# A decoder layer's chunked mLSTM on eight cores: transposes and gate product of the normalised numerators placed behind the second projection of a step

### What does this kernel compute?

```python
# per prompt: T = 16 meta + 2048 tokens; per sample sequence: 8 tokens; 4 heads of 256
u_a, z_a, q, k, v, o, z_b, i_pre, f_pre = jnp.split(rms_norm(h, norm_w) @ w_in, cuts, axis=-1)
y_a = mixed(u_a) * pool_scale * silu(z_a)          # causal pooling branch
# mLSTM, chunk by chunk, state (C, n, m)
s   = einsum('bhtd,bhsd->bhts', q, k) * W
num = inter * (q @ C) + s @ v
qn  = inter * (q @ n) + sum(s)
ht  = num / maximum(abs(qn), exp(-m_t))
C_new = decay * C + (w_end * k)^T v
# behind it
hn  = (ht - mean(ht)) * rsqrt(var(ht) + EPS) * mhln_w
y_b = hn * sigmoid(o) * silu(z_b)
y   = h + concatenate([y_a, y_b]) @ w_out          # then a final rms_norm
```

### What was edited?

`pe_H5` and `dve_H5` of the chunk of two steps before are emitted directly behind the second unit of fill (TensorE) and the first output addition (VectorE), ahead of `pe_NR`, `pe_U`, `pe_T1` and of `dve_stats`, `dve_U`, `dve_T2`, where they stood at the end of the step. The order of uses in `bank_table` follows. The sample part (SC), once for each head, stays at the end.

```diff
--- before.py
+++ after.py
@@ -213,6 +213,10 @@
                 rotate([("vk", h, t)], range(2))
                 seq.append((("S", h, t), 2))
         rotate(after, range(2))
+        if s >= 2:
+            h2, t2 = step_of(s - 2)
+            if t2 >= 1 and h2 < 4:
+                seq.append((("ph", h2, t2), 2))
         if s >= 1:
             h1, t1 = step_of(s - 1)
             if h1 < 4:
@@ -226,8 +230,6 @@
                     seq.append((("US", h1, t1 - 1), 7))
         if s >= 2:
             h2, t2 = step_of(s - 2)
-            if t2 >= 1 and h2 < 4:
-                seq.append((("ph", h2, t2), 2))
             if t2 == 16:
                 seq.append((("ph", h2, SC), 2))
     for j in (15, 16):
@@ -1313,6 +1315,10 @@
                         pe_S(pe, h, t)
                 for u in after:
                     pe_unit(pe, u)
+                if s >= 2:
+                    h2, t2 = step_of(s - 2)
+                    if t2 >= 1 and h2 < 4:
+                        pe_H5(pe, h2, t2)
                 if s >= 1:
                     h1, t1 = step_of(s - 1)
                     if h1 < 4:
@@ -1326,8 +1332,6 @@
                             pe_T1(pe, h1, t1 - 1)
                 if s >= 2:
                     h2, t2 = step_of(s - 2)
-                    if t2 >= 1 and h2 < 4:
-                        pe_H5(pe, h2, t2)
                     if t2 == 16:
                         pe_H5(pe, h2, SC)
             for j in (15, 16):
@@ -1423,6 +1427,10 @@
                 for use in fill_of(s)[0]:
                     if use[0] == "out":
                         dve_out_add(dve, use[1], 0)
+                if s >= 2:
+                    h2, t2 = step_of(s - 2)
+                    if t2 >= 1 and h2 < 4:
+                        dve_H5(dve, h2, t2)
                 if s >= 1:
                     h1, t1 = step_of(s - 1)
                     if h1 < 4:
@@ -1442,8 +1450,6 @@
                     dve_out_norm(dve, s - 57)
                 if s >= 2:
                     h2, t2 = step_of(s - 2)
-                    if t2 >= 1 and h2 < 4:
-                        dve_H5(dve, h2, t2)
                     if t2 == 16:
                         dve_H5(dve, h2, SC)
             dve_out_norm(dve, 13)
```

### Where does the old version spend its time?

The page is one execution under the profiler, slowest core; times in us unless marked ns, Lnnn a source line. Parts: engine busy times, 40 slices in busy tenths (PEclk is TensorE's granted clock), DMA queues, the critical chain, the costliest instruction groups (busy, mean ns, idle before and its releaser), DMA issues.

```text
span 870.4 us, 15520 instructions; the slowest of 8 cores (858.5 to 870.4 us)
## 1 busy us (share of the span) xinstructions
PE 743.8 (85%) x4528; PEld 385.5 (44%) x4528; DVE 434.5 (50%) x1009; ACT 300.3 (35%) x637; POOL 120.1 (14%) x255
## 2 busy tenths in 40 slices
PE   1998899999899999989999889999768778778763
PEld 1644444545345555545554545555323333333321
DVE  2855355264625665546655556544533454353542
ACT  3643323333225444444444444444321221211111
POOL 2520000000001221111221121110111011011120
PEclk9999899999999999999999999999878988898998
DMA  8994030133053235327252573422557222433484
GB/s 214 266 190 86 3 59 2 26 51 67 19 101 70 73 76 130 88 41 168 73 122 86 74 102 118 107 65 64 119 95 223 73 96 74 146 88 106 122 49 169
DMA packets 51889, 84.81 MB, mean 97 GB/s; under 512 B 5190, under 2 KB 40130, under 8 KB 51794
## 3 DMA queue, kind: packets, MB, share of 16 engines
q1 hardware_dynamic: 46338, 64.41, 27.6%
q0 software_dynamic: 5472, 19.42, 14.9%
HBM read 75.83 MB, written 27.85 MB: 119 GB/s over the span
## 4 chain that ended last, share of the span: by engine, by line
PE 57%; DVE 21%; issue 10%; DMA 8%; ACT 2%; DVEq 1%; POOL 1%; SPq 0%; ACTq 0%; POOLq 0%
PE ps L656 33%; PE ps L1228 10%; DVE reg_a L1134 4%; DVE reg_a L1097 4%; DMA yT<-xp 3%; DVE yT L1199 3%; DMA xnT<-xp 3%; DVE stt L1149 2%; PE ps L941 2%; PE ps L676 2%; DVE xnT L1262 2%; PE ps L1076 2%; PE ps L960 2%; DVE xnT L1244 2%; PE ps L992 2%
## 5 line engine op out<-in xcount | busy, mean ns | idle before, releaser
L656 PE MATMUL ps<-xnT,wslot 128*128 128x512 bf16 (+2 forms) x1920 | 392.1, 353 | 9.1 <-ACT reg_a L772 4.9
L656 PEld LDWEIGHTS ps<-xnT,wslot 128*128 128x128 bf16 x1920 | 169.0, 99 | 177.7 <-issue 23.7
L1228 PE MATMUL ps<-wslot,yT 128*128 128x512 bf16 x544 | 146.6, 426 | 50.6 <-DVE yT L1199 23.6
L1149 DVE BATCH_NORM_STATS2 stt<-ps 128x6 f32<-128x256 f32 x68 | 29.3, 431 | 175.2 <-PE ps L1076 175.2
L1228 PEld LDWEIGHTS ps<-wslot,yT 128*128 128x128 bf16 x544 | 55.4, 107 | 130.2 <-issue 89.1
L1167 POOL TENSOR_TENSOR stt<-stt,mhalf 128x1 f32<-128x1 f32 x68 | 37.3, 549 | 468.8 <-DVE stt L1160 468.8
L1184 ACT ACTIVATE reg_a<-ps,stt 128x256 bf16<-128x256 f32 x68 | 38.2, 563 | 111.3 <-POOL stt L1169 111.3
L871 DVE SCALAR_TENSOR_TENSOR yT<-ps,cst,yT 128x512 bf16<-128x512 f32 (+1 forms) x40 | 26.5, 670 | 64.4 <-ACT yT L781 59.7
L1007 DVE SCALAR_TENSOR_TENSOR reg_a<-ps,EX,cst 128x128 bf16<-128x128 f32 x68 | 23.9, 351 | 66.1 <-PE ps L992 53.3
L960 PE MATMUL ps<-wslot,xnT 128*128 128x256 bf16 (+1 forms) x432 | 56.0, 273 | 0.4
L982 ACT ACTIVATE reg_a<-ps,EX 128x256 bf16<-128x256 bf16 (+1 forms) x68 | 32.0, 471 | 50.4 <-PE ps L964 50.4
(11 more groups left out here) (165 smaller groups left out, 798.7 us busy)
## 6 DMA issues: line engine op xcount, KB each, us to landing
reg_a<-sC SPq DMA_DIRECT2D x64, 256.0 KB, 3.6
C_sample<-reg_a SPq DMA_DIRECT2D x64, 256.0 KB, 2.7
wslot<-wi POOLq DMA_DIRECT2D x28, 512.0 KB, 9.9
yT<-xp SPq DMA_DIRECT2D x16, 512.0 KB, 12.4
xnT<-xp SPq DMA_DIRECT2D x16, 512.0 KB, 10.5
y_prompt<-xnT SPq DMA_DIRECT2D x16, 512.0 KB, 5.5
wslot<-wo POOLq DMA_DIRECT2D x8, 512.0 KB, 9.9
C_prompt<-reg_a SPq DMA_DIRECT2D x4, 256.0 KB, 8.9
```

The costliest lines, as they stand in the source:

```text
L656: ins = pe.matmul(out=ps[:, bank, 0:n], lhsT=wt[:, k, f0:f0 + 128], rhs=xnT[:, k, c0:c0 + n], start=(k == 0), stop=(k == 7))
L1149: dve.bn_stats(out=s[:, 0:6], in_=ps[:, bank, 0:256]).then_inc(*tick("dve_st", i, 0))
L1228: ins = pe.matmul(out=ps[:, bank, :], lhsT=yT[:, ic, c0:c0 + 128], rhs=wt[:, o0:o0 + 512], start=(ic == 0), stop=(ic == 15))
```

### How fast was the old version?

| what | value |
|---|---|
| time, median of 3 runs | 864.57 us (864.43 to 864.6) |
| the profiled execution: span of its slowest core (core 5) | 870.4 us |
| spans of the eight cores in it | 858.5 to 870.4 us |
| PE busy | 743.8 us (85%) |
| DVE busy | 434.5 us (50%) |
| ACT busy | 300.3 us (35%) |
| chain that ended last, by engine | PE 57%, DVE 21%, issue 10%, DMA 8% |

### What was predicted before the run?

From step 55 on a ring through TensorE and VectorE, not one engine's work, was taken to bound the step; 864.6 - 19 - 13 - 2 + 2 = 832.6, rounded to 833 us, 8 times in 10 between 818 and 848.

### What happened to the run time?

Change in run time: -6.9%.

The changed kernel takes 804.25 us (median) where the kernel before took 864.43 us in the same comparison: ratio 0.9306, 95% interval 0.9286 to 0.9327, or 60 us less. One of the five runs of the changed kernel took 900.21 us, with the cores of one die at a lower granted clock, and stands outside the ratio.

A forecast was written before the change was run, and what follows sets the result against it.

The forecast's parts named there:

- both waits would go: Output product's wait for the gate product, 23.6 us in 14 waits, goes; of the scores' 15.0 us in 29, 13 go.
- The scores' term: Earlier heads: projection of scores waits for the gate product over bank 2, 15.0 us in 29 waits; 13 us should go.
- The clock's term: Stretch from step 55 on, granted clock 0.89: fewer pauses may raise it, taken as 2 us gained.
- The wait in the output steps: From step 55 on: output product's 23.6 us wait for the gate product goes, a fifth returns, 19 us gained.
- a longer wait for the addition: Output steps: a fifth of the removed 23.6 us returns here, as VectorE's ring is only 0.6 us shorter.
- The 2 us feared in steps without a second projection: Few steps lacking a second projection: transposes now wait for VectorE's scores, some 2 us expected back.
- The way to a slower time: Transposes wait for VectorE's scores: 0.3 us in some 65 steps, no output gain, 884 us; slower by over 0.2%: 0.04.

### Why was the prediction wrong by half of the gain?

**What the time came from, outright.** The product of the turned numerators with the gates (the gate product) was the last work of VectorE in a step (step 17 h + t takes chunk t of head h, and from 55 on the output product runs beside it), and TensorE waited for it in two places of nearly every step: the scores of the next step share a bank of PSUM with it, and the fifteenth matmul of each output tile reads it. Moved ahead of VectorE's statistics and state updates it ends long before either. With VectorE's product alone moved, to between its statistics and its state update, and TensorE's order untouched, the kernel took 0.9348 of the time before; the whole change took 0.9306. A part of the gain is TensorE's clock: 76.8 us of the span were at half the clock before and 37.9 after, worth some 19 us, of which 14.3 lie in the output steps, where the wait for the gate product was shown to bring the falls. For the rest of the 19 no run shows the cause. Where the product is early for the first three heads alone the ratio was 0.9686, for the last head alone 0.9639: the two effects add up to the whole.

**That both waits would go** was right. The wait of the output product for the gate product, 23.6 us before, is absent after, and that of the scores, 15.0 us, as well. A third wait for it, which the prediction did not name, shrank too: the transposes, four times, 8.1 us before and 1.0 after.

**The scores' term was mis-sized: 13 us were given for this wait in the earlier heads, and heads 0 to 2 got 31.9 us shorter (353.3 to 321.4, median over the cores of the profiled executions).** It was taken from the idle time that the profile names, 15.0 us in 29 waits, of which a regular one is 0.30 us. The starts of the matmuls tell another size. Before, in a regular step of core 5 (turned keys, weight load of the scores, scores, second projection: start, duration, operation, idle before):

```profile
402.01 0.28 PE L964 MATMUL ps<-ident,kT 128*128 128x128 bf16 x2
...
402.55 0.13 PEld L992 LDWEIGHTS ps<-qT,kT 128*128 128x128 bf16 x2 [0.44 <-issue]
402.58 0.27 PE L992 MATMUL ps<-qT,kT 128*128 128x128 bf16 x2 [0.30 <-DVE yT L1199]
...
402.81 1.89 PE L656 MATMUL ps<-xnT,wslot 128*128 128x512 bf16 x8
```

After:

```profile
392.31 0.28 PE L966 MATMUL ps<-ident,kT 128*128 128x128 bf16 x2
392.37 0.15 PEld L994 LDWEIGHTS ps<-qT,kT 128*128 128x128 bf16 x2
392.42 0.28 PE L994 MATMUL ps<-qT,kT 128*128 128x128 bf16 x2
...
392.53 1.89 PE L658 MATMUL ps<-xnT,wslot 128*128 128x512 bf16 x8
```

From keys to scores it is 0.57 us before and 0.11 after, from scores to the projection 0.23 and 0.11: the step loses 0.58 us where the line says 0.30. The idle time is counted from the modelled end of the matmul before, and its 0.28 us of duration would have lain under the next ones had nothing waited; behind the wait the first weight load is not hidden either. The Trainium skill, "TensorE: Matmul & The Clock Gate", section "Step-by-step: what each phase is for", says that TensorE may load weights ahead of matmuls still in flight. This trace agrees: after, the scores' weights are loaded from 392.37 on, beside the keys' matmuls that began at 392.31; before, only from 402.55 on, 0.03 us ahead of the matmul that had waited. Nor were 29 waits all. Two more lines of the waits before belong to the gate product:

```profile
PE ps L1191 <- DVE yT L1199: 8.1, 4, 2.7
...
PE ps L992 <- ACT reg_a L1184: 2.6, 9, 0.3
```

The nine waits of the scores that are put down to ScalarE are the same wait: in each the scores start 0.25 us behind the end of the gate product, as in the regular step above, and they are gone after as well. So 38 steps waited on this core, and 36 of the 51 steps of these heads, by the median over the cores, got shorter by over 0.5 us. Of the transposes' waits two, 3.6 us, lie in these heads. Two falls of the clock, 5.3 us at half rate, went as well and are 2.7 us of the 31.9. An estimate from these figures: 17.6 us of idle time in 38 waits, 0.28 us more for each, 3.6 and 2.7 are 34.5 us, less 2.2 us that TensorE's work for the sample sequences now waits for the gate product at the turns of these heads.

**The clock's term was mis-sized: 2 us were given.** In the twelve output steps from 55 on, which went from 155.3 to 126.3 us, the time at half the clock went from 34.0 to 5.4 us, so 14.3 us of the 29.0 gained there are clock; over the whole span it is 76.8 to 37.9 us, 19 us. The prediction named the way, fewer pauses and a higher clock, but gave it 2 us with no working. The mean of 0.89 that it quotes for 60 us is 6.6 us lost in that stretch alone. It was 3.4 us of half clock in nearly every step from 58 on, behind two pauses, of 1.7 us for the gate product and 1.3 us for the bank of the second half. Step 58 is the first with both pauses, at these lengths, ahead of its output matmuls, and from there on each core has eight or nine falls of 3.4 us in nine steps, where one of 6.8 counts as two and one or two steps have none. That the pauses are the cause of the falls was shown from both sides. Extra matmuls in the first pause of the otherwise unchanged kernel brought the step from 13.5 to 11.85 us at a granted clock of 1.00, and the kernel to 0.9833 of its time. A wait of 1.4 to 1.7 us put back into the changed kernel brought six or seven falls back on each core and cost 26 us. Its output steps are 22.1 us longer, with 21.4 us more at half the clock; half of that, 10.7, is clock, and the rest the wait's own length. Whether the number of the pauses counts, their sum or their share of the step, these runs do not separate. The Trainium skill, same page, section "A second HAM failure mode: psum-queue depth-cycling", tells of a stream of 512-column matmuls whose short, frequent idle times between groups make the clock swing between its two levels. By that rule fewer pauses in the output steps give clock back; the runs agree, with 34.0 against 5.4 us at half the clock.

**The wait in the output steps was about right.** 19 us were given for the output product's wait for the gate product. The 29.0 us of steps 55 to 66 less the clock's 14.3 are 14.7, and part of the 4.7 us behind them is the same. A part did return as a longer wait for the addition, as forecast, though less than the fifth estimated: in a regular step that pause is 1.44 to 1.49 us after and was 1.27, 0.2 back of 1.7.

**The 2 us feared in steps without a second projection** came about as forecast. In steps 51 to 54 the transposes now wait 2.8 us for VectorE's product on the scores and 2.6 us for its product of the sample part, once each, where the numerators had waited 2.8 us before. These steps together went from 34.6 to 35.4 us, with 2.0 us less at half the clock.

**The way to a slower time**, transposes held up in every step by a VectorE late with the scores, did not occur. The second projection or output half lies between scores and transposes, 1.7 us at the least, and VectorE was done. An output step of core 5 after the change shows it (second half, transposes, product, statistics, next first half):

```profile
691.85 3.61 PE L1230 MATMUL ps<-wslot,yT 128*128 128x512 bf16 x16 [1.49 <-DVE xnT L1246]
...
695.30 0.28 PE L1193 MATMUL ps<-ident,reg_a 128*128 128x128 bf16 x2
...
695.68 0.61 DVE L1201 SCALAR_TENSOR_TENSOR yT<-ps,mh,yT 128x128 bf16<-128x128 bf16 x2 [3.98 <-PE ps L1193]
...
696.21 0.42 DVE L1151 BATCH_NORM_STATS2 stt<-ps 128x6 f32<-128x256 f32 x1
...
696.70 3.63 PE L1230 MATMUL ps<-wslot,yT 128*128 128x512 bf16 x16
```

The product runs from 695.68 beside the numerator matmuls, the statistics begin 0.91 us behind the transposes' start, and the first half behind them runs to its end in one piece.

### What carries over to other kernels?

Price a short wait on TensorE by the distance between starts in a step with it and one without, not by the idle time printed: here 0.58 us against 0.30. Where the granted clock of a stage is between its two levels, look at it step by step, and take the pauses that stand ahead of each fall as worth their length and half of the fall: here a pause of 1.7 us was worth 3.2, 1.5 of length and 1.7 of clock. A wait can stand in the table under another engine's name: compare its end with the end of the work that you suspect. On an engine that works in order, put what others wait for ahead of what nobody waits for yet; that move on VectorE alone gave a ratio of 0.9348, where the move on both engines gave 0.9306.

### What did the runs show of the hardware?

Added work made a kernel faster: 96 matmuls of 512 columns, 1.7 us in each of 12 steps, gave a ratio of 0.9833, as TensorE's clock then stayed at 2.4 GHz (granted 1.00) in steps 56 to 66 instead of spending 3.4 us of nearly every step from 58 on at 1.2. One pause of 1.5 us in a step of 10.3 us brought no fall in steps 56 to 66 on any core; two, of 1.7 and 1.3 us, brought eight or nine falls of 3.4 us in the nine steps from 58 to 66 of each core, and two of 1.4 to 1.7 and 1.3 us six or seven. In the kernel before a step with both pauses lasts 11.8 us without a fall and 13.5 with one.

The same kernel before took 864.4 and 863.9 us in two comparisons and 872.6 in a third, which ran on another chip than the second, so ratios are compared here and not times.
